# Routed experts of a hybrid decoder step: down product with the weights stationary, result turned and weighed in pieces

**Trace summary.** The page is one execution under the profiler, slowest core; times in us unless marked ns, Lnnn a source line. Parts: engine busy times, 40 slices in busy tenths (PEclk is TensorE's granted clock), DMA queues, the critical chain, the costliest instruction groups (busy, mean ns, idle before and its releaser), DMA issues.

```text
span 1174.2 us, 33059 instructions
## 1 busy us (share of the span) xinstructions
PE 1078.7 (92%) x14462; PEld 769.7 (66%) x14463; DVE 735.9 (63%) x1721; ACT 225.6 (19%) x468; POOL 338.4 (29%) x328
## 2 busy tenths in 40 slices
PE   7999997978899998999999999999999999999986
PEld 6877886766643575766666666666666666666652
DVE  0788968699676869695555555555555555455425
ACT  2156421222464121010110011110111011100113
POOL 2000100000000004265444444444444544445310
PEclk9999998888789999899999999999999999999998
DMA  7211131430463385799999999999999999999425
GB/s 209 72 55 54 54 91 24 93 100 5 158 224 131 136 335 204 261 362 371 342 352 347 358 349 344 360 362 356 341 332 343 352 356 342 346 344 380 137 56 205
DMA packets 92159, 283.07 MB, mean 241 GB/s; under 512 B 22591, under 2 KB 49728, under 8 KB 67173
## 3 DMA queue, kind: packets, MB, share of 16 engines
q1 hardware_dynamic: 74685, 243.55, 56.5%
q0 software_dynamic: 16384, 34.14, 11.9%
q10 hardware_dynamic: 944, 3.24, 0.8%
HBM read 260.93 MB, written 36.65 MB: 253 GB/s over the span
## 4 chain that ended last, share of the span: by engine, by line
PE 63%; DVE 10%; issue 5%; ACT 2%; DMA 1%; SPq 0%; POOLq 0%; DVEq 0%; ACTq 0%
PE ph L2303 32%; PE ph L2331 19%; PE ph L1510 2%; DVE w_exp L166 2%; PE pt L875 2%; PE pst L1406 1%; PE pt L1425 1%; PE ph L1492 1%; DMA scr_f<-arena,row 1%; PE pz_late L1450 1%; PE pz_late L1451 1%; PE pt L1419 0%; PE pz_late L1533 0%; PE pt L1428 0%; DVE w_exp L2280 0%
## 5 line engine op out<-in xcount | busy, mean ns | idle before, releaser
L2303 PE MATMUL ph<-arena,w_exp 128*64 128x96 f32 x8192 | 386.4, 249 | 40.0 <-issue 39.2
L2303 PEld LDWEIGHTS ph<-arena,w_exp 128*64 128x64 f32 x8192 | 353.6, 139 | 66.9 <-issue 62.2
L910 POOL DMA_INDIRECT x_area<-scr_x,piece_row x192 | 218.8, 1140 | 73.4 <-issue 73.4
L2331 PE MATMUL ph<-w_exp,arena 128*96 128x512 f32 x512 | 234.9, 601 | 3.4 <-issue 1.9
L2358 POOL DMA_INDIRECT scr_f<-arena,row x64 | 94.2, 1472 | 308.2 <-DVE arena L2349 275.6
L510 PE MATMUL pz<-w_exp 128*128 128x260 f32 x672 | 159.8, 396 | 0.3 <-ACT w_exp L325 0.3
L2331 PEld LDWEIGHTS ph<-w_exp,arena 128*96 128x96 f32 x512 | 78.6, 162 | 115.2 <-issue 106.8
L510 PEld LDWEIGHTS pz<-w_exp 128*128 128x128 f32 x672 | 130.6, 197 | 23.8 <-issue 2.7
L2319 DVE TENSOR_TENSOR arena<-arena,ph 128x192 f32<-128x192 f32 x64 | 22.6, 354 | 185.5 <-ACT arena L2312 185.5
L2312 ACT ACTIVATE arena<-ph 128x192 f32<-128x192 f32 x64 | 21.1, 330 | 556.2 <-PE ph L2303 547.6
L2349 DVE TENSOR_SCALAR arena<-ph,row_weight 96x512 f32<-96x512 f32 x64 | 47.8, 747 | 100.7 <-PE ph L2331 100.6
(11 more groups left out here) (369 smaller groups left out, 1080.2 us busy)
## 6 DMA issues: line engine op xcount, KB each, us to landing
w_exp<-in_exp_up_dram SPq DMA_DIRECT2D x64, 1024.0 KB
w_exp<-in_exp_down_dram SPq DMA_DIRECT2D x64, 1024.0 KB
w_exp<-in_exp_gate_dram SPq DMA_DIRECT2D x64, 1024.0 KB
w_exp<-in_w_in_dram SPq DMA_DIRECT2D x22, 512.0 KB, 3.9
w_exp<-in_x_prompt_dram SPq DMA_DIRECT2D x8, 512.0 KB, 5.2
w_exp<-in_w_out_dram SPq DMA_DIRECT2D x2, 2048.0 KB, 11.4
w_exp<-scr_f SPq DMA_DIRECT2D x8, 512.0 KB, 4.5
x_area<-scr_x,piece_row POOLq DMA_INDIRECT x192
```

The lines of the kernel that those rows point to most:

```text
L910: nc.gpsimd.indirect_dma_start(m.x_pieces[:, s, r, :], None, m.scr_x1.rearrange("t (q c) -> (t q) c", q=QUADS), bass.IndirectOffsetOnAxis( ...
L2303: last = nc.tensor.matmul(pgu[64 * half:64 * half + 64, s % 2, (2 * part + j) * CAP:(2 * part + j + 1) * CAP], w[job.slot][:, k, f0:P * ha ...
L2331: last = nc.tensor.matmul(pyl[0:CAP, c, :], hid[:, s % 2, j, :], m.expert_down[job.slot][:, j, c * 512:(c + 1) * 512], start=(j == 0), sto ...
```

**Old kernel.**

| | before |
|---|---|
| median of 3 runs | 1175.29 us |
| lowest, highest | 1174.84, 1180.22 us |
| the profiled execution | 1175.97 us, span 1174.2 us |
| TensorE matmul busy | 1078.7 us, 92% of the span |
| VectorE busy | 735.9 us, 63% |
| ScalarE busy | 225.6 us, 19% |
| GpSimd busy | 338.4 us, 29% |
| moved by DMA | 283.07 MB, 241 GB/s on average |
| TensorE's share of the chain that ended last | 63% |

**Reference program.**

```python
def block_fn(args):
    t_idx, g, e = args
    xb = x2d[t_idx]
    hb = jax.nn.silu(xb @ exp_gate[e]) * (xb @ exp_up[e])
    return (hb @ exp_down[e]) * g[:, None]
...
routed = jax.ops.segment_sum(yb.reshape(P, -1), buf_t, num_segments=T)
```

**Patch.** The down product has the weights stationary, 64 neighbouring columns at a time, and the 96 tokens moving: 32 matmuls for each expert where there were 4, written turned (columns on partitions, tokens along the row) into two banks of PSUM, alternating between two pairs of banks. VectorE turns the 32 x 32 blocks from PSUM to SBUF in two instructions. ScalarE scales by the gate and moves the pieces to rows of the list in 12 instructions of 32 partitions x 256 elements. The gates are kept in a copy for each of the four groups of 32 partitions. GpSimd waits with the gathers of expert q+4 until the gate and up products of expert q+1 are done.

```diff
--- before.py
+++ after.py
@@ -842,7 +842,7 @@
     m.found = sb("found", [32, RUNS, 2])
     m.piece_row = sb("piece_row", [P, STEPS, RUNS], U32)
     m.row = sb("row", [CAP, STEPS], U32)
-    m.row_weight = sb("row_weight", [P, STEPS, 2])
+    m.piece_weight = sb("piece_weight", [P, STEPS, RUNS])
     m.member_ready = sem("member_ready")
     m.list_done = sem("list_done")
     m.entry_ready = sem("entry_ready")
@@ -894,9 +894,10 @@
     last.then_inc(m.pieces_ready, 1)
     ch.link(nc.vector.tensor_reduce(found[:, :, 1], entry[:, :, 3:6], AX, ALU.add))
     for r in range(RUNS):
-        last = nc.vector.tensor_copy(m.row_weight[32 * r:32 * (r + 1), s, :], found[:, r, :])
-    ch.link(last)
-    nc.vector.tensor_scalar(m.row[:, s:s + 1], m.row_weight[0:CAP, s, 0:1], float(TT), None, ALU.add).then_inc(m.weight_ready, 1)
+        nc.vector.tensor_scalar(m.row[32 * r:32 * (r + 1), s:s + 1], found[:, r, 0:1], float(TT), None, ALU.add)
+    for quad in range(QUADS):
+        last = nc.vector.tensor_copy(m.piece_weight[32 * quad:32 * (quad + 1), s, :], found[:, :, 1])
+    last.then_inc(m.weight_ready, 1)
 
 
 def gather(nc, m, pool, job):
@@ -2158,7 +2159,7 @@
 
 def experts(nc, m, ctx_out, work):
 
-    row, row_weight = m.row, m.row_weight
+    row, piece_weight = m.row, m.piece_weight
     gathered, added, x_ready, weight_ready, waits_over = m.gathered, m.added, m.x_ready, m.weight_ready, m.waits_over
 
     def sb(name, shape, dt=F32):
@@ -2173,15 +2174,18 @@
     hid = view(m.arena, m.AT_INVERSE + 4 * CAP, 2, 2, CAP)
     y_list = view(m.arena, m.AT_X1, 2, D)[0:CAP]
     jobs3 = view(m.arena, m.AT_X1 + 2 * D, m.EXTRA, E)
+    y_pieces = view(m.arena, 0, 2, RUNS, QW)
+    assert 2 * RUNS * QW <= AT_X
     assert AT_X + 2 * KD * CAP <= m.AT_INVERSE and 8 * CAP <= m.AT_X1 - m.AT_INVERSE
     pl, px, pgu, pyl = m.pl, m.px, m.pgu, m.pyl
+    py_t = ((pyl[:, 0, :], pyl[:, 1, :]), px)
 
     gu_done = sem("gu_done")
     sig_ready = sem("sig_ready")
     hid_ready = sem("hid_ready")
     y_done = sem("y_list_done")
-    y_act = sem("y_act_ready")
-    y_dve = sem("y_dve_ready")
+    y_turned = sem("y_turned")
+    y_weighed = sem("y_weighed")
     silu_ready = sem("silu_ready")
     jobs_counted = sem("jobs_counted")
     overflow_over = sem("overflow_over")
@@ -2324,34 +2328,43 @@
         q, s = job.q, job.s
         pe.wait_ge(hid_ready, q + 1)
         pe.wait_ge(m.down_loaded[job.slot], job.filled)
-        for c in range(2):
-            if job.has_before(1):
-                pe.wait_ge((y_act, y_dve)[c], q)
+        if job.has_before(2):
+            pe.wait_ge(y_turned, 2 * (q - 1))
+        for k in range(KD):
+            bank, at = (0, k) if k < KA else (1, k - KA)
             for j in range(2):
-                last = nc.tensor.matmul(pyl[0:CAP, c, :], hid[:, s % 2, j, :], m.expert_down[job.slot][:, j, c * 512:(c + 1) * 512],
-                                        start=(j == 0), stop=(j == 1))
-            last.then_inc(y_done, 1)
-
-    def weigh_act(act, job):
+                for half in range(2):
+                    last = nc.tensor.matmul(py_t[s % 2][bank][64 * half:64 * half + 64, at * CAP:(at + 1) * CAP],
+                                            m.expert_down[job.slot][:, j, 512 * half + 64 * k:512 * half + 64 * k + 64], hid[:, s % 2, j, :],
+                                            start=(j == 0), stop=(j == 1))
+            if k in (KA - 1, KD - 1):
+                last.then_inc(y_done, 1)
+
+    def turn_y(dve, job):
         q, s = job.q, job.s
-        act.wait_ge(y_done, 2 * q + 1)
+        for bank, (k0, k1) in enumerate(((0, KA), (KA, KD))):
+            dve.wait_ge(y_done, 2 * q + bank + 1)
+            if job.has_before(2) and bank == 0:
+                dve.wait_ge(y_weighed, q - 1)
+            nc.vector.transpose(y_pieces[:, s % 2].rearrange("p r (k c) -> p r k c", k=KD)[:, :, k0:k1, :],
+                                py_t[s % 2][bank][:, 0:(k1 - k0) * CAP].rearrange("p (k r t) -> p r k t", r=RUNS, t=32)).then_inc(y_turned, 1)
+
+    def weigh(act, job):
+        q, s = job.q, job.s
+        act.wait_ge(y_turned, 2 * q + 2)
         act.wait_ge(weight_ready, q + 1)
         if job.has_before(2):
             act.wait_ge(added[s % 2], 16 * job.pair)
-        nc.scalar.activation(y_list[:, s % 2, 0:512], pyl[0:CAP, 0, :], ACT.Copy, scale=row_weight[0:CAP, job.l, 1:2]).then_inc(y_act, 1)
-
-    def weigh_dve(dve, job):
-        q, s = job.q, job.s
-        dve.wait_ge(y_done, 2 * q + 2)
-        dve.wait_ge(weight_ready, q + 1)
-        if job.has_before(2):
-            dve.wait_ge(added[s % 2], 16 * job.pair)
-        nc.vector.tensor_scalar(y_list[:, s % 2, 512:1024], pyl[0:CAP, 1, :], row_weight[0:CAP, job.l, 1:2], None, ALU.mult).then_inc(y_dve, 1)
+        for quad in range(QUADS):
+            for r in range(RUNS):
+                to = y_list[32 * r:32 * (r + 1), s % 2, :].rearrange("t (h k g c) -> t h g k c", h=2, k=KD, g=2)[:, quad // 2, quad % 2]
+                last = nc.scalar.activation(to, y_pieces[32 * quad:32 * (quad + 1), s % 2, r, :].rearrange("t (k c) -> t k c", k=KD), ACT.Copy,
+                                            scale=piece_weight[32 * quad:32 * (quad + 1), job.l, r:r + 1])
+        last.then_inc(y_weighed, 1)
 
     def add_rows(pool, job):
         q, s = job.q, job.s
-        pool.wait_ge(y_act, q + 1)
-        pool.wait_ge(y_dve, q + 1)
+        pool.wait_ge(y_weighed, q + 1)
         if job.has_before(2):
             pool.wait_ge(added[s % 2], 16 * job.pair)
         pool.sem_inc(waits_over)
@@ -2413,7 +2426,7 @@
                 gate_up(pe, Job(q + 1), (1,))
 
         def body(k, ex):
-            pe.wait_ge(y_act, E)
+            pe.wait_ge(y_turned, 2 * E)
             pe.wait_ge(o_member_ready, 2 * k + 2)
             for i in range(NT):
                 last = nc.tensor.matmul(pl[0:CAP, 0, 0:6], o_member[:, i, :], m.table[:, bass.ds(ex, 1), i, :].rearrange("p o c -> p (o c)"),
@@ -2451,8 +2464,7 @@
 
         pe.wait_ge(overflow_over, 1)
         pe.wait_ge(hid_ready, E)
-        pe.wait_ge(y_act, E)
-        pe.wait_ge(y_dve, E)
+        pe.wait_ge(y_turned, 2 * E)
         for i in range(TM - 1):
             pe.wait_ge(f_loaded[i], 16)
             sum_rows(i, f[i], True)
@@ -2506,7 +2518,7 @@
                     dve.wait_ge(m.f_stored[i], 16)
             if q < 4:
                 count_jobs(q)
-            weigh_dve(dve, Job(q))
+            turn_y(dve, Job(q))
             if q + 2 == E:
                 gate_mul(dve, Job(q + 1))
 
@@ -2566,7 +2578,7 @@
         for q in range(E):
             if q + 2 < E:
                 gate_act(act, Job(q + 1))
-            weigh_act(act, Job(q))
+            weigh(act, Job(q))
             if q + 2 == E:
                 gate_act(act, Job(q + 1))
 
@@ -2601,6 +2613,7 @@
         pool.wait_ge(m.zeros_stored, 16 * NT)
         for q in range(E):
             if q + AHEAD < E:
+                pool.wait_ge(gu_done, q + 2)
                 gather(nc, m, pool, Job(q + AHEAD))
             add_rows(pool, Job(q))
 
```

**Estimate beforehand.** TensorE was taken to set the pace, the DMA close behind. Of 131 us off TensorE's path the bytes leave 27 us up to the last load and 30 behind it, 57 less a little for later gathers: 1120 us, 1092 to 1150.

**After the run.** Change in run time: +0.77%.

The kernel before took 1178.78 us (median of 10 runs), the changed one 1187.03 us (10 runs, 1184.13 to 1191.76). The ratio is 1.0077, with a 95% interval of 1.0055 to 1.0098: 0.8% slower, where 5% faster was forecast.

The account below looks back on a forecast made before the run.

Parts of the forecast that it names:

- TensorE sets the pace in the loop: Experts' loop: TensorE, busy 94% of the time, sets the pace, with the DMA engines close behind at 352 GB/s.
- The price of the new down product: Down product: from 3.7 us an expert to 32 matmuls of 52 ns each, 1.7 us in all.
- 131 us off TensorE's path: Down product in the loop: 2.0 us less on TensorE's path per expert, 131 us over 64.
- The idle time in front of gate and up: Gate and up: 40.0 us idle, added to 386.4 us busy and spread over 8192 to give 52 ns each.
- What is added lies off that path: Loop: VectorE's turning costs about 1.6 us for 0.75 saved; ScalarE's twelve pieces some 0.4 us each, about 5 us a step.
- The DMA engines as a ceiling: Loads and loop end: at 366 GB/s 27 us less until the last load, 30 us less behind it, together 57 us.
- The way to a slower kernel: ScalarE: pieces of 1 us each make 12.3 us a step in place of 10.9, about 1270 us; slower given 0.06.

**Why the prediction was wrong.**

The forecast was 1120 us; the changed kernel takes 1187 us, 0.8% more than before. That TensorE sets the pace in the loop held. The main cause of the miss: TensorE's step did not get shorter. The new down product and the list behind it take 0.77 us less for each expert (3.15 against 3.92), but the gate and up products, whose work is the same, take 0.73 us more (7.35 against 6.62), because TensorE stalls in them for 1.87 us instead of 1.04 after GpSimd has issued its gathers. The long matmuls of the old down product used to cover part of that stall. With plain DMAs of fixed rows in place of GpSimd's gathers the changed kernel took 1139.9 instead of 1187.8 us, with a step of 9.66 us. The gain of the new product does not come back even then: in the 24 steps from expert 9 on a step takes 9.63 us, and 9.36 with the old product and the same plain DMAs, since single gaps of about 1.1 us a step, which go with packets of instructions, take the stall's place. What makes the changed kernel slower, and not only no faster, is ScalarE's twelve pieces: with one instruction in their place (it leaves out a quarter of the columns and the moving of the pieces) it took 1148.5 us beside 1187.8.

**The price of the new down product** was the first step that failed: 32 matmuls at 52 ns, 1.7 us an expert, where the old one took 3.7. The 52 ns were the price of a record in the trace, and each f32 matmul of the program stands as two records: gate and up have 64 matmuls in the program and 128 records for each expert. The new product has 64 records and takes about 2.9 us. The sum "131 us off TensorE's path" was 64 x 0.77 = 49 us.

**The idle time in front of gate and up**, 40.0 us with "issue" as its cause, went into that price as if it belonged to each record. It comes in one lump each step, about 2 us behind the first of three gathers. The old down product, with 8 records that start 0.43 us apart, ran through such a stall unharmed. The trace of the kernel before shows it: in three of 48 steps the gathers went out 1.1 to 1.3 us later, the stall fell under the down product, and the step took 9.36 us instead of 10.31 or more. With the wait of the gathers alone put into the kernel before, so that they run under the old down product, it took 1147.7 us instead of 1177.7: that half of the change is a gain of 2.5% by itself, and the other half takes away what it hides under. With the new down product alone the time was 1191.2 us. This overlap is what the forecast left out; its loss took back nearly all of the 49 us, 0.73 of 0.77 us a step.

**"What is added lies off that path"**, said of ScalarE's twelve pieces at 0.4 us each, failed as well. The pieces cost 0.506 us each, 6.2 us an expert. The Trainium skill, in "ScalarE: Activation LUTs", section "What ACT_TABLE_LOAD costs", gives 186 ns, 0.833 ns for each element and 93 ns for a pointer operand, measured on tiles of 128 partitions: an estimate of 492 ns for 256 elements. The trace has 506 ns, 3% more, on 32 partitions. ScalarE has room for the pieces in a step of 10.5 us, but GpSimd's add waits for the last of them, and the next gathers stand behind the add. With one instruction in place of the twelve the step fell from 10.49 to 10.11 us. That it falls because the add no longer stands right in front of the gathers is read from the timeline and was not tried by itself. At the end of the loop the pieces count in full: TensorE waits 6.65 us before the last down product, and the last add goes out at 1159.5 instead of 1144.6 us.

**The DMA engines as a ceiling** were to take back all but 57 us of the 131: 27 us were to be gained up to the last load and 30 behind it. Neither came. By the landing times in the trace the weights lie ready 49 us on average before their product in the kernel before and 48 to 49 us in the changed one, and no product waits for them. From expert 57's down product to the end the changed kernel takes 7 us more, not 30 less. A share of 1.00 at 352 GB/s looked like a full engine; with plain gathers the same engines moved 387 GB/s at 1.03. The Trainium skill says in "Perfetto Trace Analysis", section "Identifying the Most-Contended Engine", that HBM utilization is to be used for DMA in place of occupancy, which 16 engines make misleading; that the share hardly moved while the bytes per second rose by a tenth agrees. Near 387 GB/s the engines do fall behind: in the kernel before with plain gathers the weights were ready some 37 us ahead around expert 13 and 20 us ahead around expert 53, and late plain DMAs held TensorE up.

**The way to a slower kernel** that was named, pieces of 1 us that set the pace through ScalarE's own time, 1270 us in all, was the right engine with the wrong link.

Open: how a gather issued by GpSimd holds up TensorE's instructions; why the kernel before, traced on one chip alone, differs by up to 2.6% between chips; and how much of the first few microseconds lost before expert 9 is the change's.

**What to carry to other kernels.**

Before an instruction is priced by a row, count how many records of the trace one instruction of the program makes, and ask of idle time in front of a group whether it comes with each record or in one lump that something else causes. A few long matmuls are a good place to hide work that disturbs the issue of instructions; cutting them into many short ones moves the disturbance onto the path. And an engine that is half idle can still be on the path, when another engine's queue stands behind its last instruction.

**What the runs showed of the hardware.**

- Some 2 us after the first of three indirect gathers on GpSimd (1.8 and 2.5 us in the steps read), TensorE drops to about 5 short records in 0.75 us for about 2 us; the down product's 8 long records took 3.67 us over such a stretch as elsewhere. With plain DMAs of fixed rows on SyncE's queue, which move no fewer bytes, 128 short records ran through in 5.50 us.
- With 387 GB/s moving and 128 + 64 short records a step, TensorE has gaps of 0.2 to 1.8 us, most of them about 127 pairs of weight load and matmul apart. Of 70 gaps 66 end 2.0 to 2.75 us after the start of a 16 KB packet on the instruction queue. The profile's page counts 143 such packets for the changed kernel and 115 for the kernel before. That the gaps are waits for instructions is likely by this, and not shown by a run.
- Weight loads of 1 MB took 7 to 11 us on average from issue to landing at about 350 GB/s, and 15 to 21 us at 385 to 390 GB/s.
